# The second feed-forward product with u held in the array and 512 weight columns streamed

## The chip, the cores and the metric

The kernel runs on one core of one Trainium2 chip. The metric is the device time of one execution in microseconds (us). Matrix products run on TensorE (PE), elementwise work on VectorE (DVE), ScalarE (ACT) and GpSimd (POOL); SyncE (SP) and POOL issue most of the transfers. Each engine works through its own list of instructions in order and waits on semaphores; each transfer queue takes its transfers in order.

## The reference

One trunk layer on x of 512 rows (tokens) and 2048 columns, all float32. The part that matters here is its end:

```
h2 = rms_norm(x, norm2_w[l]) * (1.0 + scale2) + shift2
g, u = jnp.split(h2 @ w_ffn_in[l], 2, axis=-1)
x = x + gate2 * ((jax.nn.silu(g) * u) @ w_ffn_out[l])
```

`w_ffn_in` is 2048 x 11264 and `w_ffn_out` 5632 x 2048. Below, u is the 512 x 5632 result of `silu(g) * u`, and the second product is u times `w_ffn_out`.

## The kernel before

Every float32 product is made of three products of rounded parts (high times high, high times low, low times high), summed in PSUM. The two feed-forward products also save one multiplication in eight: a 2 x 2 block product is made of seven products of block sums instead of eight. So u is stored in memory (`u_fm`) as 22 row pairs, each with seven blocks, as high and low parts.

The second product runs over the 5632 inner rows in chunks of 8, 8 and 6 pairs (`CHUNKS`). For each chunk the seven u blocks of its pairs are loaded to `mov` (one slot of 1792 KB for each pair, by POOL, `load_mov`), and for each of four groups of 512 output columns (`OG`) there is one unit for each pair. A unit loads 512 KB of `w_ffn_out` to one of four buffers `w_raw` (SP, L628), DVE forms the four sums of weight blocks (`w_sum`), ACT and DVE make the high and low parts (`w_slot`, three of them), and PE runs 42 matmuls (L998 to L1001): seven products, two halves of 128 output columns, three parts each. The weights are stationary (`lhsT`), and 256 columns of u (tokens) move. The seven sums of a group stand in seven banks of PSUM; after the group's last unit ACT and DVE combine them (`evict`, L1361 to L1883) and DVE adds them to the output kept as columns by rows (`y_grp`, `accumulate`, L1908), which is loaded and stored by POOL between chunks. In the last chunk PE turns the finished output around (`turn_block`, L970), ACT copies it to `out_st` (L1392), and SP stores it.

The first feed-forward product runs ahead of this on the same engines, with 22 column groups of eight units; a group's u is formed by DVE and ACT (`u_product`, `u_high`, `u_low`) and stored by POOL. The slots of `mov` hold its moving operand until its last group is through, so slot s is loaded with u once unit s of that last group is done.

The kernel's order is written out by hand: one loop over units (or steps) for each engine, with semaphores between them.

## Time and profile before

| | |
|---|---|
| time, three runs | 2654.57, 2655.45, 2657.51 us (median 2655.45) |
| span of the profiled execution | 2652.6 us |
| PE busy | 2624.4 us, 99% of the span |
| DVE, ACT, POOL busy | 74%, 40%, 8% |
| transfers | 487.70 MB, mean 184 GB/s |

The profiled execution has no time of its own among the three; its span runs from the first to the last instruction and lies 2.85 us under the median. Busy shares are means over stages with different limits. A matmul's listed duration holds the time in the array's pipeline, so the distance from one matmul's start to the next tells the pace, not the duration.

### The profile page before, as it was taken

How to read it: one execution, taken by the hardware profiler on the slowest of the kernel's cores; microseconds unless marked ns; L12 is line 12 of the kernel's file. 1: busy time of each engine (PE TensorE's matmuls, PEld its weight loads, DVE VectorE, ACT ScalarE, POOL GpSimd, SP SyncE). 2: the span in 40 equal slices, each digit the busy share in tenths (PEclk: the TensorE clock that was granted, in tenths of full speed). 3: DMA queues.
4: the chain of work that ended last, by engine and by line, in shares of the span. 5: the costliest groups of instructions: out<-in, count | busy, mean ns of one | idle time of the engine just before them, and what ended most of it. 6: DMA issues, size and time to landing. Idle time of an engine off the chain costs nothing.

```text
span 2652.6 us, 44421 instructions
## 1 busy us (share of the span) xinstructions
PE 2624.4 (99%) x17076; PEld 2394.7 (90%) x17076; DVE 1967.8 (74%) x3102; ACT 1064.6 (40%) x1445; POOL 210.9 (8%) x228
## 2 busy tenths in 40 slices
PE   7999999999999999999999999999999999999999
PEld 7777888888888888888899999999999999999998
DVE  6878888843333467755568888888888889888896
ACT  5443333443333322222354444444444444334343
POOL 0000000010001111133000000000000010010100
PEclk9999999999999999999999999999999999999999
DMA  9967666533333367777434554554454469495763
GB/s 360 317 199 210 194 192 196 160 102 96 99 100 104 111 210 235 246 226 226 135 96 159 160 166 129 163 161 131 160 164 134 159 229 338 153 362 179 263 213 120
DMA packets 387484, 487.70 MB, mean 184 GB/s; under 512 B 18932, under 2 KB 314120, under 8 KB 386792
## 3 DMA queue, kind: packets, MB, share of 16 engines
q1 hardware_dynamic: 348912, 352.47, 42.3%
q0 software_dynamic: 32752, 126.75, 13.7%
q10 hardware_dynamic: 5640, 5.89, 0.6%
q8 instruction: 135, 2.21, 0.4%
q14 instruction: 45, 0.37, 0.0%
HBM read 415.32 MB, written 69.73 MB: 183 GB/s over the span
## 4 chain that ended last, share of the span: by engine, by line
PE 92%; DVE 3%; issue 1%; DMA 1%; SPq 1%; ACT 1%; DVEq 0%; ACTq 0%
PE bank L998 16%; PE bank L1001 16%; PE bank L1000 16%; PE bank L658 12%; PE bank L660 12%; PE bank L659 12%; PE bank L739 2%; PE bank L823 1%; DMA ramp_w<-in_w_ada 1%; PE bank L849 1%; SPq L551 1%; PE bank L812 1%; DVE ada_acc L1470 1%; PE bank L947 1%; PE bank L949 1%
## 5 line engine op out<-in xcount | busy, mean ns | idle before, releaser
L998 PE MATMUL bank<-mov,w_slot 128*128 128x256 f32 x3472 | 980.3, 282 | 0.8 <-ACT blocks L1361 0.8
L1001 PE MATMUL bank<-mov,w_slot 128*128 128x256 f32 x3472 | 978.9, 282 | 0.0
L1000 PE MATMUL bank<-mov,w_slot 128*128 128x256 f32 x3472 | 978.6, 282 | 0.0
L998 PEld LDWEIGHTS bank<-mov,w_slot 128*128 128x128 f32 x3472 | 661.7, 191 | 1.1 <-ACT blocks L1361 1.0
L1000 PEld LDWEIGHTS bank<-mov,w_slot 128*128 128x128 f32 x3472 | 662.1, 191 | 0.0
L1001 PEld LDWEIGHTS bank<-mov,w_slot 128*128 128x128 f32 x3472 | 661.6, 191 | 0.0
L658 PE MATMUL bank<-h_hi,w_hi 128*128 128x512 f32 x1248 | 492.6, 395 | 0.0
L660 PE MATMUL bank<-h_hi,w_lo 128*128 128x512 f32 x1248 | 486.9, 390 | 0.0
L659 PE MATMUL bank<-h_lo,w_hi 128*128 128x512 f32 x1248 | 485.8, 389 | 0.0
L1449 DVE TENSOR_TENSOR w_lo<-w_raw,w_hi 128x1024 fp32r<-128x1024 f32 x188 | 233.6, 1243 | 306.4 <-ACT w_hi L1028 306.0
L1300 ACT ACTIVATE w_slot<-w_raw 128x768 fp32r<-128x768 f32 x248 | 209.6, 845 | 542.3 <-PE bank L1001 537.8
L1028 ACT ACTIVATE w_hi<-w_raw 128x1024 fp32r<-128x1024 f32 x188 | 198.9, 1060 | 488.5 <-PE bank L660 379.6
L1780 DVE TENSOR_TENSOR w_slot<-w_raw,w_slot 128x768 fp32r<-128x768 f32 (+1 forms) x264 | 255.8, 969 | 178.4 <-ACT w_slot L1300 150.2
L1785 DVE TENSOR_TENSOR w_slot<-w_sum,w_slot 128x1024 fp32r<-128x1024 f32 x248 | 301.6, 1216 | 0.0
L660 PEld LDWEIGHTS bank<-h_hi,w_lo 128*128 128x128 f32 x1248 | 234.2, 188 | 49.8
L658 PEld LDWEIGHTS bank<-h_hi,w_hi 128*128 128x128 f32 x1248 | 234.5, 188 | 48.6 <-DVE w_lo L1449 1.4
L659 PEld LDWEIGHTS bank<-h_lo,w_hi 128*128 128x128 f32 x1248 | 234.5, 188 | 47.6
L1304 ACT ACTIVATE w_slot<-w_sum 128x1024 fp32r<-128x1024 f32 x248 | 259.7, 1047 | 28.2 <-DVE w_sum L1774 27.7
L1470 DVE SCALAR_TENSOR_TENSOR ada_acc<-w_raw,small_all,ada_acc 128x256 f32<-128x256 f32 x448 | 191.8, 486 | 13.1 <-DMA w_raw<-in_w_ada 13.1
L1762 DVE TENSOR_TENSOR w_sum<-w_raw 128x512 f32<-128x512 f32 x248 | 169.2, 682 | 6.8 <-DMA w_raw<-in_w_ffn_out 6.1
L1769 DVE TENSOR_TENSOR w_sum<-w_sum,w_raw 128x256 f32<-128x256 f32 x248 | 103.3, 417 | 0.0
L1774 DVE TENSOR_TENSOR w_sum<-w_sum,w_raw 128x256 f32<-128x256 f32 x248 | 103.2, 416 | 0.0
(264 smaller groups left out, 2778.5 us busy)
## 6 DMA issues: line engine op xcount, KB each, us to landing
w_raw<-in_w_ffn_in SPq DMA_DIRECT2D x352, 256.0 KB, 3.1
w_raw<-in_w_ada SPq DMA_DIRECT2D x128, 512.0 KB
w_raw<-in_w_ffn_out SPq DMA_DIRECT2D x88, 512.0 KB, 6.1
u_fm<-u_stage POOLq DMA_DIRECT2D x22, 1792.0 KB, 8.5
mov<-u_fm POOLq DMA_DIRECT2D x22, 1792.0 KB, 22.1
w_raw<-in_w_in SPq DMA_DIRECT2D x128, 256.0 KB
w_raw<-in_w_in SPq DMA_DIRECT2D x60, 512.0 KB
ramp_w<-in_w_ada SPq DMA_DIRECT2D x24, 1024.0 KB, 13.0
```

What stands on the lines that cost most here:

```text
L658: nc.tensor.matmul(bank[b][:], lhsT=whi[:, cols], rhs=xh, start=first_k, stop=False)
L659: nc.tensor.matmul(bank[b][:], lhsT=whi[:, cols], rhs=xl, start=False, stop=False)
L660: mm = nc.tensor.matmul(bank[b][:], lhsT=wlo[:, cols], rhs=xh, start=False, stop=last_k)
L998: nc.tensor.matmul(dst, lhsT=wh, rhs=xh, start=s == 0 and t == 0, stop=False, skip_group_check=True)
L1000: nc.tensor.matmul(dst, lhsT=wh, rhs=xl, start=False, stop=False, skip_group_check=True)
L1001: mm = nc.tensor.matmul(dst, lhsT=wl, rhs=xh, start=False, stop=last, skip_group_check=True)
L1300: nc.scalar.activation(blk(slot_hi(v), 0, 3), blk(e_raw_slot(v), 1, 3), ACT.Copy).then_inc(hi_p, 1)
L1304: nc.scalar.activation(blk(slot_hi(v), 3, 4), sums(v)[:], ACT.Copy).then_inc(hi_s, 1)
L1449: v.tensor_tensor(lo, raw, hi.bitcast(F32), ALU.subtract).then_inc(lo_done, 1)
L1470: v.scalar_tensor_tensor(out=acc, in0=wk, scalar=ck, in1=acc, op0=ALU.mult, op1=ALU.add).then_inc(ada_mac, 1)
L1780: nc.vector.tensor_tensor(blk(slot_lo(v), 0, n), blk(e_raw_slot(v), b, n), blk(slot_hi(v), 0, n).bitcast(F32), ALU.subtract).then_inc(lo_p, 1)
L1785: nc.vector.tensor_tensor(blk(slot_lo(v), 3, 4), sums(v)[:], blk(slot_hi(v), 3, 4).bitcast(F32), ALU.subtract).then_inc(lo_s, 1)
```

## The change

The second product is written anew. It has six groups: three chunks times two halves of 1024 output columns (`GROUPS`). A group has seven products, taken one after the other over all rows of the chunk (`PRODUCTS`), and each product has one step for two pairs: four steps in the first two chunks, three in the last (154 steps in all). In a step u is stationary (128 inner rows x 128 tokens) and 512 columns of weight move: two inner tiles, two token tiles and three parts make 12 matmuls. The weight operand of a product is made in place in step buffers: `xw` holds in turn b11, t, r and n; `yw` holds b12, then q; `zw` holds b22; `ww` holds b21 and has two buffers, the others four. ACT makes the high part in one of three ring buffers (`high_2`), DVE the low part (`low_2`), and DVE makes t, r, q and n (`form_t` and so on). The sums of several products stand in the same two banks: a finished one is copied or added to `y_t` before the next goes on adding to the bank. The output is now rows by columns; it is kept in `y_tm` between chunks, and in the last chunk POOL scales it by gate2 and adds the residual, which PE turns around.

```diff
+PRODUCTS = ((1, "b11", "a"), (3, "t", "c"), (5, "r", "a"), (2, "b21", "b"), (4, "q", "a"), (6, "b22", "c"), (0, "n", "a"))
+OG = D // (2 * S)
+STEPS = [(i, idx, d) for i in range(NG) for idx in range(7) for d in range(GROUPS[i][3])]
+RING2 = 3
...
+            def load_w(i, d, k, n, dst, got):
+
+                c, g, p0, steps = GROUPS[i]
+                t0, c0 = 2 * (p0 + 2 * d) + k, (2 * g + n) * S
+                sp.dma_start(two(dst), w_fo_k[:, t0:t0 + 3:2, c0:c0 + S]).then_inc(got, 16)
+
+            def load_b21(i, d):
+                m = S_BASE[i] + d
+                if m >= 2:
+                    before = (i, d - 2) if d >= 2 else (i - 1, GROUPS[i - 1][3] - 2 + d)
+                    sp.wait_ge(*formed(before[0], "n", before[1]))
+                elif m == 0:
+                    sp.wait_ge(u_stored, 16 * FG)
+                load_w(i, d, 1, 0, ww[m % 2], g_landed[m % 2])
...
+                if i == 0 and idx == 0:
+                    pe.wait_ge(mov_landed[2 * d], 16)
+                    pe.wait_ge(mov_landed[2 * d + 1], 16)
+                if i == 0 and idx == 1 and d == steps - 1:
+                    pe.wait_ge(mov_rest, 32)
+                pe.wait_ge(lo_p, NV + q + 1)
+                wh, wl = hi_ring[q % RING2], lo_ring[q % RING2]
+                for s in range(2):
+                    x = piece(2 * d + s, u_piece)
+                    for t in range(2):
+                        xh, xl = x[:, t * P:(t + 1) * P], x[:, HB + t * P:HB + (t + 1) * P]
...
+                        nc.tensor.matmul(dst, lhsT=xh, rhs=tile(wh, s), start=first, stop=False, skip_group_check=True)
+                        nc.tensor.matmul(dst, lhsT=xh, rhs=tile(wl, s), start=False, stop=False, skip_group_check=True)
+                        mm = nc.tensor.matmul(dst, lhsT=xl, rhs=tile(wh, s), start=False, stop=last, skip_group_check=True)
+                mm.then_inc(e_unit, 1)
...
+                if q >= RING2:
+                    act.wait_ge(e_unit, NV + q - RING2 + 1)
...
+                nc.scalar.activation(hi_ring[q % RING2][:], source[:], ACT.Copy).then_inc(hi_p, 1)
...
+            def form_n(i, d):
+                dve.wait_ge(lo_p, NV + step_no(i, 3, d) + 1)
+                v.tensor_tensor(xw[d][:], ww[(S_BASE[i] + d) % 2][:], xw[d][:], ALU.subtract).then_inc(sums_done, 1)
...
+                    v.tensor_tensor(tile(scaled, t), bank[pair(i, "a")[t]][:], g2, ALU.mult).then_inc(last_steps, 1)
+                dve.wait_ge(gated, gated_no(4 * NG - 1))
...
+                if idx == 3 and d:
+                    form_n(i, d - 1)
...
+            def load_first_mov(s):
+
+                pool.wait_ge(e_unit, NV - PAIRS + s + 1)
...
+                if s < PAIRS - 1:
+                    pool.dma_start(dst, src).then_inc(mov_landed[s], 16)
+                else:
+                    b = PRODUCTS[0][0]
+                    pool.dma_start(dst[:, b:b + 1], src[:, b:b + 1]).then_inc(mov_landed[s], 16)
...
+                pool.wait_ge(y_stored[r % 3], 16 * (r // 3))
+                if GROUPS[r // 4][0]:
+                    pool.dma_start(two(y_t[r % 3]), y_place(r, y_tm)).then_inc(y_landed[r % 3], 16)
...
+                pool.wait_ge(e_unit, NV + done_no(OG * c - 1, idx))
...
+                nc.gpsimd.tensor_tensor(y, y, g2b[:, n0:n0 + S][:, None, :].to_broadcast([P, 2, S]), ALU.mult
+                                        ).then_inc(gate_mul, 1)
+                pool.wait_ge(xt_copied, 2 * TB + m + 1)
+                pool.wait_ge(gate_mul, gated_no(r))
+                nc.gpsimd.tensor_tensor(y, y, two(x2t[m % 4]), ALU.add).then_inc(gated, 1)
```

Where PE starts the second product, the list before has this (`mov` holds u, the number behind `w_slot` is its buffer; each unit waits for its own slot of `mov`):

```order
L998 MATMUL bank<-mov,w_slot_93 128x256 [waits lo_s,ev_act,lo_p,mov_landed0]
L1000 MATMUL bank<-mov,w_slot_93 128x256
L1001 MATMUL bank<-mov,w_slot_93 128x256
L998 MATMUL bank<-mov,w_slot_93 128x256
L1000 MATMUL bank<-mov,w_slot_93 128x256
...
L998 MATMUL bank<-mov,w_slot_94 128x256 [waits lo_s,lo_p,mov_landed1]
```

and now it has this, at the same place, with the first matmul of each of the first four steps and what it waits for:

```order
L1177 MATMUL bank<-hi_ring_106,mov 128x512 [waits mov_landed1,lo_p,mov_landed0,ev_act]
L1178 MATMUL bank<-lo_ring_109,mov 128x512
L1179 MATMUL bank<-hi_ring_106,mov 128x512
...
L1177 MATMUL bank<-hi_ring_107,mov 128x512 [waits lo_p,mov_landed3,mov_landed2]
...
L1177 MATMUL bank<-hi_ring_108,mov 128x512 [waits lo_p,mov_landed5,mov_landed4]
...
L1177 MATMUL bank<-hi_ring_106,mov 128x512 [waits lo_p,mov_landed7,mov_landed6]
```

There are 1848 matmuls of 512 columns in the place of 3696 of 256, and all eight slots of `mov` are asked for within the first four steps, where before they were asked for within the first eight units.

On DVE, at the fourth product (b21) of the first group, the list now has this (`ww_104` and `ww_105` are the two buffers of `ww`; L2107 is `low_2`, L2126 `form_n`):

```order
L2107 TENSOR_TENSOR lo_ring_109<-ww_104,hi_ring_106 128x1024 [waits hi_p]
L2107 TENSOR_TENSOR lo_ring_110<-ww_105,hi_ring_107 128x1024 [waits hi_p]
L2126 TENSOR_TENSOR xw_92<-ww_104,xw_92 128x1024 [waits lo_p]
L2107 TENSOR_TENSOR lo_ring_111<-ww_104,hi_ring_108 128x1024 [waits hi_p]
L2126 TENSOR_TENSOR xw_93<-ww_105,xw_93 128x1024 [waits lo_p]
L2107 TENSOR_TENSOR lo_ring_109<-ww_105,hi_ring_106 128x1024 [waits hi_p]
L2126 TENSOR_TENSOR xw_94<-ww_104,xw_94 128x1024 [waits lo_p]
```

The third and the fourth step read the two buffers a second time, with one `form_n` ahead of each.

On SP, the loads around that place are now these (before, there was one load a unit to one of four `w_raw`):

```order
L717 DMA zw_101<-in_w_ffn_out 128x2x512
L717 DMA zw_102<-in_w_ffn_out 128x2x512 [waits u_ready]
L717 DMA zw_103<-in_w_ffn_out 128x2x512
L717 DMA ww_104<-in_w_ffn_out 128x2x512 [waits u_stored]
L717 DMA ww_105<-in_w_ffn_out 128x2x512
L717 DMA ww_104<-in_w_ffn_out 128x2x512 [waits sums_done]
L717 DMA ww_105<-in_w_ffn_out 128x2x512 [waits sums_done]
L717 DMA yw_96<-in_w_ffn_out 128x2x512 [waits lo_p]
```

The two loads that wait on `sums_done` are those of the third and the fourth step's b21; the semaphore is raised by `form_n`.

## Rows read from the trace of the kernel before

**Rows 1.** The page: busy time of the engines, share of the span, instructions.

```profile
PE 2624.4 (99%) x17076; PEld 2394.7 (90%) x17076; DVE 1967.8 (74%) x3102; ACT 1064.6 (40%) x1445; POOL 210.9 (8%) x228
```

**Rows 2.** A stretch: length, then PE, PEld, DVE, ACT, POOL busy, clock, transfer share, GB/s.

```profile
2200.00:2400.00 200.00, 200.00 (x1682) 200.00 (x1682) 171.25 (x274) 80.87 (x92) 16.10 (x19) 1.00 0.77 276
```

**Rows 3.** PE by time (start, duration): 512 columns, first and last of 19, then of 12.

```profile
1159.73 0.39 PE L660 MATMUL bank<-h_hi,w_lo 128*128 128x512 f32 x1
...
1163.81 0.39 PE L660 MATMUL bank<-h_hi,w_lo 128*128 128x512 f32 x1
...
1308.51 0.40 PE L955 MATMUL bank<-mov,w_slot 128*128 128x512 f32 x1
...
1311.08 0.39 PE L959 MATMUL bank<-mov,w_slot 128*128 128x512 f32 x1
```

**Rows 4.** POOL by time: the last three loads of mov for the first chunk.

```profile
2187.55 0.94 POOL L2101 DMA_DIRECT2D mov<-u_fm  x1 [3.86 <-PE bank L1001]
2192.48 0.94 POOL L2101 DMA_DIRECT2D mov<-u_fm  x1 [3.99 <-PE bank L1001]
2197.52 0.94 POOL L2101 DMA_DIRECT2D mov<-u_fm  x1 [4.10 <-PE bank L1001]
```

**Rows 5.** The first two of these, one stretch each: count, size, us from issue to landing.

```profile
mov<-u_fm POOLq DMA_DIRECT2D x1, 1792.0 KB, 25.5
mov<-u_fm POOLq DMA_DIRECT2D x1, 1792.0 KB, 27.0
```

**Rows 6.** Loads of w_ffn_out: 2528 to 2620, 2328 to 2329, 2483 to 2528 us.

```profile
w_raw<-in_w_ffn_out SPq DMA_DIRECT2D x17, 512.0 KB, 3.8
...
w_raw<-in_w_ffn_out SPq DMA_DIRECT2D x1, 512.0 KB, 8.4
...
w_raw<-in_w_ffn_out SPq DMA_DIRECT2D x8, 512.0 KB, 10.2
```

**Rows 7.** The chain in time order: one of 13 blocks of four transposes.

```profile
2567.84 0.44 PE bank L970 x4
```

**Rows 8.** Groups of instructions: busy us, mean ns of one, idle before.

```profile
L1304 ACT ACTIVATE w_slot<-w_sum 128x1024 fp32r<-128x1024 f32 x248 | 259.7, 1047 | 28.2 <-DVE w_sum L1774 27.7
L1785 DVE TENSOR_TENSOR w_slot<-w_sum,w_slot 128x1024 fp32r<-128x1024 f32 x248 | 301.6, 1216 | 0.0
L1896 DVE TENSOR_TENSOR u_stage<-blocks,u_stage 128x1792 fp32r<-128x1792 f32 x22 | 44.4, 2018 | 1.4 <-ACT u_stage L1385 1.4
L1863 DVE TENSOR_TENSOR blocks<-bank,blocks 128x512 f32<-128x512 f32 x32 | 21.9, 683 | 9.7 <-PE bank L1001 9.7
L2060 POOL TENSOR_TENSOR sumsq<-sumsq,sq 128x512 f32<-128x512 f32 x14 | 24.4, 1746 | 52.4 <-ACT sq L1321 51.8
```

**Rows 9.** The end by time, all engines.

```profile
2642.34 0.60 PE L970 MATMUL bank<-small_all,y_grp 128*128 128x128 f32 x4
2644.82 0.88 DVE L1908 SCALAR_TENSOR_TENSOR y_grp<-blocks,small_all,y_grp 128x256 f32<-128x256 f32 x2
2645.85 3.46 PE L970 MATMUL bank<-small_all,y_grp 128*128 128x128 f32 x16 [2.91 <-DVE y_grp L1908]
2649.35 0.60 ACT L1392 ACTIVATE out_st<-bank 128x512 f32<-128x512 f32 x1 [0.26 <-PE bank L970]
```

**Rows 10.** Other transfers of the whole span, median us to landing.

```profile
xr<-x_fm POOLq DMA_DIRECT2D x8, 512.0 KB, 7.3
y_fm<-x POOLq DMA_DIRECT2D x8, 512.0 KB, 4.4
```

**Rows 11.** Stretches with the granted clock (1.00 is 2.4 GHz), columns as in rows 2.

```profile
2644.00:2648.00 4.00, 2.08 (x11) 1.71 (x12) 3.08 (x7) 1.20 (x2) 0.00 (x0) 0.80 0.18 69
2648.00:2652.60 4.60, 1.31 (x7) 0.91 (x5) 0.00 (x0) 1.20 (x2) 0.00 (x0) 0.50 0.60 225
...
20.00:25.00 5.00, 3.52 (x17) 3.56 (x18) 4.30 (x9) 1.70 (x4) 0.00 (x0) 0.66 1.10 356
```

**Rows 12.** The same POOL line alone: shortest, median, longest ns.

```profile
L2060 POOL TENSOR_TENSOR sumsq<-sumsq,sq x14: 1285/1305/2345, 1142.8 to 1277.5; 128x512 f32<-128x512 f32 x14
```

More of the change, by code:

```diff
@@ L438, in raw_landed_at @@
         def raw_landed_at(v):
-            return sum(16 if UNITS[n][0] == 2 else 32 for n in range(v % RING, v + 1, RING))
+            return 32 * (v // RING + 1)
         def blk(t, n, k=1):
@@ L616, in _ @@
             split(E_R - 1)
-            for v, (part, g, s, steps, p, ch, n) in enumerate(UNITS):
+            for v, (part, g, s, steps) in enumerate(UNITS):
                 if v >= RING:
@@ new lines, in begin_y @@
+            def begin_y(i, idx):
+                if GROUPS[i][0] or idx >= 3:
+                    return
+                r = 4 * i + (0, 1, 2)[idx]
+                act.wait_ge(e_unit, NV + done_no(i, idx))
+                if r >= 3:
+                    act.wait_ge(y_stored[r % 3], 16 * (r // 3))
+                elif r:
+                    act.wait_ge(u_stored, 16 * FG)
+                for t in range(2):
+                    nc.scalar.activation(tile(y_t[r % 3], t), bank[pair(i, PRODUCTS[idx][2])[t]][:], ACT.Copy
+                                         ).then_inc(ev_act, 1)
@@ L1394, in _, with copy_residual @@
+            def copy_residual(i, e):
+                m = 4 * (i - NG + OG) + e
+                act.wait_ge(x_turned, 4 * TB + m + 1)
+                if m >= 4:
+                    act.wait_ge(gated, m - 3)
+                for t in range(2):
+                    op = nc.scalar.activation(tile(x2t[m % 4], t), bank[PAIR_A[(i + 1) % 2][t]][:], ACT.Copy)
+                op.then_inc(xt_copied, 1)
             high_p(1)
@@ L1415, in _ @@
                     high_s(w + 2)
-                if ends(w) is not None:
-                    evict(ends(w))
                 g = ends(w - 1)
@@ L1423, in _ @@
                     u_high(g)
-                part, g, s, steps, p, ch, n = UNITS[w]
-                if w >= 1 and ch == len(CHUNKS) - 1:
-                    pn, ps = UNITS[w - 1][6], UNITS[w - 1][2]
-                    if UNITS[w - 1][5] == ch and pn > 0 and ps >= 2:
-                        copy_out((pn - 1) * TB + ps - 2, 7)
-            copy_out((OG - 1) * TB - 1, 7)
-            for tb in TAIL:
-                copy_out((OG - 1) * TB + tb, (7, 0, 5, 1)[tb])
+                if w == NV - 2:
+                    high_2(0)
+                if w == NV - 1:
+                    high_2(1)
+                    high_2(2)
+                if ends(w) is not None:
+                    evict(ends(w))
+            for q, (i, idx, d) in enumerate(STEPS):
+                if q >= RING2:
+                    high_2(q)
+                if q == RING2:
+                    silu(FG - 1)
+                if q == RING2 + 3:
+                    u_high(FG - 1)
+                if d == 2 and (idx or i):
+                    begin_y(*((i, idx - 1) if idx else (i - 1, 6)))
+                if GROUPS[i][0] == LAST_C and d == 0 and idx >= 3:
+                    copy_residual(i, idx - 3)
         @block.vector
@@ L1971, in _ @@
                     u_low(g)
+            for q, (i, idx, d) in enumerate(STEPS):
+                last_d = GROUPS[i][3] - 1
+                if q >= RING2:
+                    low_2(q)
+                if q == RING2:
+                    u_product(FG - 1)
+                    form_t(0, 0)
+                    form_t(0, 1)
+                if q == RING2 + 1:
+                    dve.wait_ge(u_mul, 2 * FG)
+                    comb_first(b0, u_comb, 3 * (FG - 1))
+                if idx == 0 and d and q >= RING2:
+                    form_t(i, d - 1)
+                if idx == 1:
+                    if d == 0:
+                        form_t(i, last_d)
+                    else:
+                        form_r(i, d - 1)
+                if q == RING2 + 1:
+                    comb_second(b0, u_comb, 3 * (FG - 1))
+                if q == RING2 + 2:
+                    comb_third(b0, u_comb, 3 * (FG - 1))
+                if q == RING2 + 3:
+                    u_low(FG - 1)
+                if idx == 2:
+                    if d == 0:
+                        form_r(i, last_d)
+                    form_q(i, d)
+                if idx == 3 and d:
+                    form_n(i, d - 1)
+                if idx == 4 and d == 0:
+                    form_n(i, last_d)
+                if d == 2 and (idx or i):
+                    add_y(*((i, idx - 1) if idx else (i - 1, 6)))
+            add_last()
         @block.gpsimd
```

433 lines of the change are left out of this document (300 added, 133 removed).

## The prediction, made before the changed kernel ran

> **What bounds the kernel now.** I read the page first: PE is busy for 99% of the span [rows 1]. A mean says little of the stretch that is changed, so next the stretches: in the second product PE never stops, and issues 1682 matmuls in 200 us, one every 118.9 ns, with DVE at 86% and transfers well short of full [rows 2]. So this stretch is set by PE's pace alone, and nothing that waits there now is on the path. The change can win on that pace, and lose wherever PE comes to wait. Then PE by time where 512 columns move, for the new pace [rows 3]; POOL by time and the landings, for what PE will ask for early [rows 4, 5]; and the weight loads, quiet and crowded [rows 6].
>
> **The pace.** Before: 22 pairs x 4 column groups x 42 = 3696 matmuls x 118.9 ns = 439.5 us. After: 154 steps x 12 = 1848 matmuls of 512 columns. The trace has two such paces: 18 distances in 4.08 us, 0.227 us each, and 11 in 2.57 us, 0.234 us each [rows 3]. I take 0.230, between: 425.0 us, 2.76 us a step. **-14.4 us**, bounds -20.6 (0.2267) and -7.8 (0.2336).
>
> The Trainium skill (TensorE: Matmul & The Clock Gate, "Back-to-back issue gap") puts an isolated matmul at N/2.4 + 2.5 ns, an estimate of 109.2 ns at 256 columns and 215.8 at 512. By it halving the number would save only 3696 x 109.2 - 1848 x 215.8 ns = 4.8 us, and the time would be 2722 us. The row at 256 columns does not agree (118.9), so the sum goes by rows.
>
> Transposes: before the last product ends there are 12 blocks of four at 0.44 us [rows 7], 5.3 us; after, 64 transposes (the residual), 16 x 0.44 = 7.0. **+1.8 us.**
>
> **The first steps.** Slots of `mov` come free as before, one a unit, the last at 2197.5 us, when the second product starts [rows 4]. Slot 5 landed at 2187.55 + 25.5 = 2213.1, slot 6 at 2192.48 + 27.0 = 2219.5 [rows 4, 5]. Before, slot 5 was used in the sixth unit, 25 us after the start, and the lateness was hidden. Now the third step asks for slots 4 and 5 at 2197.5 + 2 x 2.76 = 2203.0: it waits 10.0 us. The fourth wants slots 6 and 7 at 2215.8; of slot 7 one block of seven goes first, some 0.9 us behind slot 6 (a seventh of the 6.4 us between the landings of 5 and 6), so 2220.4: 4.6 us. The bytes ahead of them are the same, and the weight loads beside them about as many. **+14.6 us**, bounds 8 and 17.
>
> The last u group is then still being made. `u_low` stands on DVE behind the low part of the seventh step, which starts at 2220.4 + 3 x 2.76 = 2228.7: with `form_r` (1.2) and itself (2.0 [rows 8]) u is ready near 2232. Only then may the third `zw` load start (3.8 to 8.4 us [rows 6], the store of u runs beside it), then `form_r` and low part (2.4): 2238 to 2243. PE wants that product's first step at 2220.4 + 5 x 2.76 = 2234.2. **+5 us**, bounds 0 and 9.
>
> **The second use of the two b21 buffers.** This is the largest term. With three ring buffers the high part of a step can start only when PE ends the step three before it, so weights are ready less than two steps ahead. Step 3 of product b21 needs buffer 0 again, which is free only after `form_n` of step 1; that stands behind the low part of step 2. Set 0 at the start of step 1 of this product. The high part of step 2 starts at -2.76. A hand-over costs 0.15 us (DVE ends at 2644.82 + 0.88 = 2645.70, PE starts at 2645.85 [rows 9]). High part 1.05, low part 1.22, `form_n` 1.22 [rows 8] with three hand-overs: 1.2. Load 3.8 (quiet, [rows 6]): 5.0. High and low with three hand-overs: 7.7. PE wants it at 5.5: 2.2 us of wait. Step 4 is worse: its `form_n` stands behind the low part of step 3, which has just waited. From there 1.22 + 3.8 + 1.05 + 1.22 and four hand-overs, 7.9 us, ends at 15.4; PE wants it at 7.7 + 2.76 = 10.5: 5.0 us. Together 7.2 us in a quiet group of four steps. Nothing covers it: ACT and DVE stand in the same queue, and the next product's parts come behind.
>
> Four groups have four steps. In two of them (the last of chunks 0 and 1) POOL loads one block of `mov` after each product, so the first reload runs beside a 2 MB load: 8.4 us, not 3.8 [rows 6], and 11.8 us for the group. The two groups of three steps reload once, with 0.9 us of transposes as slack: 1.3 each. 2 x 7.2 + 2 x 11.8 + 2 x 1.3 = **+40.6 us**. Bounds: 26, with landings of 3.5; 58, with 10.2 for both reloads of the crowded groups [rows 6].
>
> **The smaller ones.** The first residual of the last chunk is loaded by POOL behind the last store of y, which POOL waits for: evicted 4.1 us after the product's end (high, low, two adds of 0.68 [rows 8], hand-overs), stored in 4.4 at least [rows 10] and more behind a 1.5 MB `mov` load, say 8, then 7.3 for the load [rows 10] behind 1 MB of gate2: some 20 to 21 us, where PE wants it after 6 x 2.76 = 16.6. **+4 us**, bounds 0 and 9.
>
> The clock: after PE's 2.91 us of idleness at the end [rows 9] the granted clock is 0.80 and then 0.50, its 1.2 GHz level; 0.66 stands in 20 to 25 us [rows 11], a loss of 5 x 0.34 = 1.7 us. Seven of the new waits that PE resumes from are longer than 2.91 us (two at the start, four at step 4, one residual). **+3 us**, bounds 0 and 7 x 1.7 = 12.
>
> The end: before, 2652.6 - 2642.3 = 10.3 us lie behind the last product [rows 9]. After, DVE has four operations of 0.68 and three hand-overs, and the store 2.65 (2649.95 to 2652.6 [rows 9]): 5.8. But POOL scales and adds the last four pieces at two operations of 1024 each. A 512 one takes 1.29 to 1.75 us [rows 8, 12], so a piece takes 5.1 to 7.0. From the fourth product's end: evicted at 4.1, piece one 11.1, stored and waited for 15.7, piece two 22.7 and its issue 23.4, pieces four and three 37.4, store 41.8, at 7.0. PE ends at 9 x 2.76 + 1.8 = 26.6. So 15.2 us behind it, or 7.7 at 5.1. **+2 us**, bounds -4.5 and +14 (at 2.35 us).
>
> DVE itself keeps up: a product has at most 4 x 2 x 1.22 + 1.22 + 1.37 = 12.3 us against PE's 11.0, and the lighter ones behind it have 6 to 10. The matmuls' columns are as many as before.
>
> **The sum.** -14.4 + 1.8 + 14.6 + 5 + 40.6 + 4 + 3 + 2 = +56.6 us on the span of 2652.6: 2709.2. The median of the runs lies 2.85 above the span, so **2712 us**.
>
> **Rivals.** *The b21 waits don't bind.* If the reload landed by the time it is asked for (the chain above at a load under 1.6 us for step 3, and nearly none for step 4), the 40.6 and the clock's 3 fall away or shrink to the order of the rest: 2712 - 41 - 2 = 2669, still slower by the first steps. For it: DVE's `form_n` could come earlier than I count if the ring ran deeper. Against: the quiet loads have a median of 3.8 us [rows 6], and the list has `form_n` behind the low part that waits. Chance 0.10.
>
> *All transfers come in time, faster than before.* The losses are all waits on transfers. If they stay under 10.6 us together (the pace -14.4, transposes and end +3.8), the kernel is not slower; with none, 2655.5 - 10.6 = 2645. It needs slot 5 landed at 2203 and not at 2213, and the reloads as above. For it: the weight bytes are the same as before and the crowd at the start has the same loads of `mov`. Against: both landings are measured rows of the same loads in the same order [rows 5]. Chance 0.05.
>
> *POOL and the crowd take more.* POOL's operations at the longest row (2.35 us [rows 12]), both reloads crowded, and the clock low after each wait: 2712 + 12 + 17 + 9 = 2750. For it: POOL's mean row is well over its median, so it is slowed at times. Against: the second reload comes after the `mov` load has landed. Chance 0.13.
>
> **Chances and range.** The forecast has 0.72. Its own range, from the bounds of the b21 term (26 to 58) and of the first steps, is 2685 to 2740. The range 2676 to 2746 leaves out most of the first two rivals and part of the third, about 2 in 10. A measurement of this kernel tells about 0.2%, 5 us, from no change: faster 0.04, within 0.02, slower 0.94.
>
> **What would show it.** In the profile after: 1848 matmuls 0.227 to 0.234 us apart inside a step; PE waiting at the third and fourth step for `mov` loads, 15 us in all; PE idle at steps 3 and 4 of product b21 in each of four groups, ended by DVE's low part, which waits on ACT, which waits on a load to `ww`; about 2 and 5 us where it is quiet. POOL's last output store after DVE's last. I am wrong if PE is busy through those steps, if the loads to `mov` land in half the time, or if the pace is 0.237 or more.

## The result, and the profile after

The changed kernel takes **2726.9 us** (median of 4 runs, 2724.9 to 2727.9) against 2655.3 for the kernel before in the same session: a ratio of **1.0267, 95% interval 1.0255 to 1.0280**. The forecast was 2712, between 2676 and 2746. The profiled execution has a span of 2724.6 us where that of before has 2652.6: **+72.0 us** to account for, where the sum of the prediction was +56.6.

The page of the changed kernel, its busy times and the chain that ended last:

```profile
PE 2631.8 (97%) x15228; PEld 2312.6 (85%) x15228; DVE 1936.7 (71%) x2798; ACT 1056.9 (39%) x1411; POOL 277.6 (10%) x275
...
PE 82%; DMA 6%; DVE 5%; issue 2%; ACT 1%; POOL 1%; SPq 1%; DVEq 0%; POOLq 0%; ACTq 0%
```

Beside [rows 1], PE fell from 99 to 97% of a longer span: it now stands still for about 93 us of the span, not 28. Where it does not stand, it has the forecast pace. The same columns as [rows 2], of a stretch of the second product in which nothing was late:

```profile
2280.00:2330.00 50.00, 50.00 (x218) 40.77 (x217) 38.01 (x36) 21.05 (x22) 3.98 (x5) 1.00 0.59 195
```

Next PE's waits over the second product (total us, times, longest):

```profile
PE bank L1177 <- DVE lo_ring L2107: 31.9, 14, 5.5
PE bank L1150 <- DMA x2f<-y_fm: 11.6, 1, 11.6
PE bank L1177 <- issue: 10.5, 1, 10.5
PE bank L1177 <- DMA mov<-u_fm: 3.0, 1, 3.0
PE bank L1150 <- DVE y_t L2149: 1.2, 1, 1.2
```

These 58 us are the waits themselves. The rest of the loss is that PE restarts slowly. To split all of it I took every distance between PE's starts from the second product's first matmul (2197.62 us) to its last (2712.15 us): 1712 of the 1847 are normal, 0.2306 us each; what a distance has above that is either a wait, put down to its place, or a slow matmul of up to 0.43 us, put down to the clock.

| term, us | predicted | measured |
|---|---|---|
| pace, 1848 matmuls | -14.4 | -13.4 |
| transposes | +1.8 | +1.0 |
| first steps, `mov` loads | +14.6 | +13.8 |
| last u group and `zw` | +5 | +2.2 |
| b21, reloads of `ww` | +40.6 | +27.9 |
| first residual of the last chunk | +4 | +11.8 |
| low clock | +3 | +21.1 |
| DVE slowed by POOL in the last chunk | none | +5.6 |
| behind the last matmul | +2 | +1.9 |
| sum | +56.6 | +71.9 |

Now the places. **The first steps** are as forecast: PE by time (start, duration, the wait in brackets) and, against [rows 4, 5], the landings of slots 5 and 6, issued at 2188.12 and 2193.05 us.

```profile
2213.76 0.76 PE L1177 MATMUL bank<-hi_ring,mov 128*128 128x512 f32 x1 [10.51 <-issue]
2221.72 0.77 PE L1177 MATMUL bank<-hi_ring,mov 128*128 128x512 f32 x1 [2.98 <-DMA mov<-u_fm]
...
2238.73 0.47 PE L1177 MATMUL bank<-hi_ring,mov 128*128 128x512 f32 x1 [1.51 <-DVE lo_ring L2107]
```

```profile
mov<-u_fm POOLq DMA_DIRECT2D x1, 1792.0 KB, 25.5
...
mov<-u_fm POOLq DMA_DIRECT2D x1, 1792.0 KB, 27.7
```

The first wait is labelled "issue", because the profile shows no releaser for it; it ends at 2213.76, and slot 5 lands at 2188.12 + 25.5 = 2213.6. That is how a label without a name is resolved: by the landing that coincides. The third row is the first step of the third product, for which the last u group's `zw` loads are wanted.

**Product b21 of the first group**, DVE, ACT and PE by time:

```profile
2250.38 1.22 DVE L2126 TENSOR_TENSOR xw<-ww,xw 128x1024 f32<-128x1024 f32 x1
2256.42 1.23 DVE L2107 TENSOR_TENSOR lo_ring<-ww,hi_ring 128x1024 fp32r<-128x1024 f32 x1 [4.82 <-ACT hi_ring L1569]
2257.56 1.22 DVE L2126 TENSOR_TENSOR xw<-ww,xw 128x1024 f32<-128x1024 f32 x1
2263.72 1.22 DVE L2107 TENSOR_TENSOR lo_ring<-ww,hi_ring 128x1024 fp32r<-128x1024 f32 x1 [4.94 <-ACT hi_ring L1569]
```

```profile
2255.32 1.06 ACT L1569 ACTIVATE hi_ring<-ww 128x1024 fp32r<-128x1024 f32 x1 [6.12 <-DMA ww<-in_w_ffn_out]
...
2262.63 1.06 ACT L1569 ACTIVATE hi_ring<-ww 128x1024 fp32r<-128x1024 f32 x1 [5.28 <-DMA ww<-in_w_ffn_out]
```

```profile
2257.70 0.50 PE L1177 MATMUL bank<-hi_ring,mov 128*128 128x512 f32 x1 [1.58 <-DVE lo_ring L2107]
2265.00 0.50 PE L1177 MATMUL bank<-hi_ring,mov 128*128 128x512 f32 x1 [4.23 <-DVE lo_ring L2107]
```

Read it as the chain of the prediction: the difference that frees the buffer at 2250.38, 1.22 long; the load until 2255.3; high part, low part; PE at 2257.70. The load took 3.7 us, as a quiet one in [rows 6]. Then the second link, which stands behind that low part: 2257.56 to 2265.00, 7.4 us, while PE has 2.8 us of work. Both waits are there, in the order and at the steps foreseen.

**The residual.** POOL by time around the start of the last chunk, and PE's first transposes. PE reaches them at 2579.4, six steps of 2.76 us into the chunk, which so begins near 2562.8.

```profile
2570.86 0.72 POOL L2412 DMA_DIRECT2D y_t<-y_tm  x1 [11.36 <-DMA y_tm<-y_t]
2571.57 0.85 POOL L2419 DMA_DIRECT2D mov<-u_fm  x1
2572.41 0.71 POOL L2468 DMA_DIRECT2D y_tm<-y_t  x1
2581.90 0.72 POOL L2412 DMA_DIRECT2D y_t<-y_tm  x1 [8.77 <-DMA y_tm<-y_t]
2582.61 0.58 POOL L2455 DMA_DIRECT2D g2b<-g_row  x1
2583.18 1.51 POOL L2430 DMA_DIRECT2D x2f<-y_fm  x2
```

```profile
2591.16 1.94 PE L1150 MATMUL bank<-small_all,x2f 128*128 128x128 f32 x8 [11.62 <-DMA x2f<-y_fm]
```

**DVE against POOL**, in the last chunk, DVE by time and then POOL:

```profile
2646.06 1.28 DVE L2149 TENSOR_TENSOR y_t<-bank,y_t 128x512 f32<-128x512 f32 x2
2647.26 4.08 DVE L2107 TENSOR_TENSOR lo_ring<-xw,hi_ring 128x1024 fp32r<-128x1024 f32 x1
2651.27 3.38 DVE L2113 TENSOR_TENSOR xw<-yw,xw 128x1024 f32<-128x1024 f32 x1
```

```profile
2647.89 2.37 POOL L2445 TENSOR_TENSOR y_t<-y_t,g2b 128x1024 f32<-128x1024 f32 x1
2650.41 3.17 POOL L2449 TENSOR_TENSOR y_t<-y_t,x2t 128x1024 f32<-128x1024 f32 x1
```

A low part that takes 1.2 us elsewhere takes 4.1 here, the next difference 3.4; the first ends 1.1 us after POOL's first operation, the second 1.1 us after POOL's second. PE waits 2.8 us for it. At another place of the last chunk it is POOL that is held up, 3.3 us for the operation that took 2.4 above, while DVE's keeps its 1.2:

```profile
2618.65 1.21 DVE L2107 TENSOR_TENSOR lo_ring<-zw,hi_ring 128x1024 fp32r<-128x1024 f32 x1
```

```profile
2618.82 3.31 POOL L2445 TENSOR_TENSOR y_t<-y_t,g2b 128x1024 f32<-128x1024 f32 x1 [13.66 <-DVE y_t L2149]
```

**The end** shows the same pair, DVE's last additions (512 columns, two inputs in SBUF) and POOL's last operation, where [rows 8] have 0.68 us for one such operation from a bank:

```profile
2713.88 5.56 DVE L2163 TENSOR_TENSOR y_t<-scaled,y_t 128x512 f32<-128x512 f32 x2
```

```profile
2716.29 2.60 POOL L2449 TENSOR_TENSOR y_t<-y_t,x2t 128x1024 f32<-128x1024 f32 x1
```

What ends last is POOL's store of this piece, as forecast; it is issued at 2719.19 us and lands 3.7 us later, 1.4 us after DVE's last store:

```profile
2719.19 0.75 POOL L2474 DMA_DIRECT2D out<-y_t  x1 [0.30 <-POOL y_t L2449]
```

So the tail behind the last matmul is 12.2 us, beside 10.3 in [rows 9].

**The clock**, stretches behind three waits (columns as in [rows 11]; the granted clock is the third number from the end):

```profile
2213.76:2218.35 4.59, 4.59 (x11) 3.62 (x12) 1.56 (x2) 0.00 (x0) 0.00 (x0) 0.53 1.03 385
2346.95:2352.20 5.25, 4.96 (x12) 3.62 (x12) 1.08 (x1) 0.38 (x1) 0.00 (x0) 0.60 0.30 100
2591.00:2595.50 4.50, 4.34 (x15) 3.79 (x16) 0.00 (x0) 0.00 (x0) 0.75 (x1) 0.50 0.19 54
```

The level is 1.2 GHz, and a matmul there takes 0.43 us, not 0.23. The step that begins at 2346.95 takes 4.8 us in all, not 2.76.

### The profile page after: what moved, and what is told of

It is laid out like the page before. It is cut to its first block, busy times and chain, and to the rows that moved or that the text cites. A ratio compares the mean times of both kernels' runs of the same rounds, so it can differ in the third digit from the quotient of the medians.

```text
span 2724.6 us, 40311 instructions
## 1 busy us (share of the span) xinstructions
PE 2631.8 (97%) x15228; PEld 2312.6 (85%) x15228; DVE 1936.7 (71%) x2798; ACT 1056.9 (39%) x1411; POOL 277.6 (10%) x275
## 3 DMA queue, kind: packets, MB, share of 16 engines
q0 software_dynamic: 34304, 131.48, 13.8%
## 4 chain that ended last, share of the span: by engine, by line
PE 82%; DMA 6%; DVE 5%; issue 2%; ACT 1%; POOL 1%; SPq 1%; DVEq 0%; POOLq 0%; ACTq 0%
PE bank L784 12%; PE bank L786 12%; PE bank L785 12%; PE bank L1111 10%; PE bank L1114 10%; PE bank L1113 10%; PE bank L1177 3%; PE bank L1178 3%; PE bank L1179 3%; PE bank L865 2%; DMA ww<-in_w_ffn_out 2%; DMA y_tm<-y_t 1%; PE bank L949 1%; DVE lo_ring L2107 1%; DMA mov<-u_fm 1%
## 5 line engine op out<-in xcount | busy, mean ns | idle before, releaser
L1111 PE MATMUL bank<-mov,w_slot 128*128 128x256 f32 x2240 | 632.0, 282 | 0.8 <-ACT blocks L1530 0.8
L1114 PE MATMUL bank<-mov,w_slot 128*128 128x256 f32 x2240 | 631.6, 282 | 0.0
L1113 PE MATMUL bank<-mov,w_slot 128*128 128x256 f32 x2240 | 631.5, 282 | 0.0
L1111 PEld LDWEIGHTS bank<-mov,w_slot 128*128 128x128 f32 x2240 | 426.9, 191 | 1.1 <-ACT blocks L1530 1.0
L1113 PEld LDWEIGHTS bank<-mov,w_slot 128*128 128x128 f32 x2240 | 427.2, 191 | 0.0
L1114 PEld LDWEIGHTS bank<-mov,w_slot 128*128 128x128 f32 x2240 | 426.9, 191 | 0.0
L1177 PE MATMUL bank<-hi_ring,mov 128*128 128x512 f32 x616 | 252.1, 409 | 45.4 <-DVE lo_ring L2107 31.9
L1990 DVE TENSOR_TENSOR w_slot<-w_raw,w_slot 128x768 fp32r<-128x768 f32 (+1 forms) x176 | 171.9, 977 | 124.3 <-ACT w_slot L1469 96.1
L1469 ACT ACTIVATE w_slot<-w_raw 128x768 fp32r<-128x768 f32 x160 | 135.1, 844 | 319.5 <-PE bank L1114 314.9
L1178 PE MATMUL bank<-lo_ring,mov 128*128 128x512 f32 x616 | 249.3, 405 | 0.0
L1179 PE MATMUL bank<-hi_ring,mov 128*128 128x512 f32 x616 | 248.2, 403 | 0.0
L1680 DVE SCALAR_TENSOR_TENSOR ada_acc<-w_raw,small_all,ada_acc 128x256 f32<-128x256 f32 x448 | 191.7, 485 | 13.3 <-DMA w_raw<-in_w_ada 13.3
L1995 DVE TENSOR_TENSOR w_slot<-w_sum,w_slot 128x1024 fp32r<-128x1024 f32 x160 | 194.6, 1216 | 0.0
L1177 PEld LDWEIGHTS bank<-hi_ring,mov 128*128 128x128 f32 x616 | 120.4, 195 | 79.3 <-DVE lo_ring L2107 32.7
```

The costliest lines, as they stand in the source:

```text
L1111: nc.tensor.matmul(dst, lhsT=wh, rhs=xh, start=s == 0 and t == 0, stop=False, skip_group_check=True)
L1113: nc.tensor.matmul(dst, lhsT=wh, rhs=xl, start=False, stop=False, skip_group_check=True)
L1114: mm = nc.tensor.matmul(dst, lhsT=wl, rhs=xh, start=False, stop=last, skip_group_check=True)
L1177: nc.tensor.matmul(dst, lhsT=xh, rhs=tile(wh, s), start=first, stop=False, skip_group_check=True)
L1178: nc.tensor.matmul(dst, lhsT=xh, rhs=tile(wl, s), start=False, stop=False, skip_group_check=True)
L1179: mm = nc.tensor.matmul(dst, lhsT=xl, rhs=tile(wh, s), start=False, stop=last, skip_group_check=True)
```

## The experiments

The kernel before was timed again in each session: 2655.3 us beside experiments 1 to 4, 2655.9 beside 5 and 6, 2655.5 beside 7 and 8, 2655.4 beside 9. Experiments 1 to 4 each change the changed kernel; 5 puts the first three together, and 6 to 9 each build on the one before.

**1. The difference in its own step's place.** Theory: the b21 waits come from `form_n` standing behind the next low part. Rival: the loads to `ww` are late by themselves.

```diff
-                if idx == 3 and d:
-                    form_n(i, d - 1)
-                if idx == 4 and d == 0:
-                    form_n(i, last_d)
+                if idx == 3:
+                    form_n(i, d)
```

> Only the order of DVE's list is changed: each form_n stands right behind the low part of its own step, one step earlier than in the changed kernel. My theory: PE's waits at steps 3 and 4 of product b21 (27.9 us in all in the changed kernel) come from that order, since the load to ww can start only when form_n is done; one step earlier, step 4's load no longer stands behind step 3's wait. The waits then fall to about 5 us, what is left being beside the loads of mov, and the low clock behind them (about 10 us) to about 2: 2690 to 2702 us. Rival: the loads themselves are too slow or start late on their queue, whatever DVE does: the waits stay within 5 us of 27.9, and the time at 2720 to 2728.

Measured: 2699.4 us, 1.0168 (1.0151 to 1.0185). PE's waits between 2250 and 2530 us, the changed kernel first, then this one:

```profile
PE bank L1177 <- DVE lo_ring L2107: 24.0, 8, 5.5
```

```profile
PE bank L1177 <- DVE lo_ring L2107: 6.4, 3, 3.0
```

27.6 us are gained. The profiled runs lie 30.2 us apart: 18.3 of waits in the four-step groups, 9.6 of low clock (20.3 to 10.7) and 2.1 at the tail. The theory holds, and two positions in a list of DVE's work were worth over a third of the loss. What is left there are the reloads beside a `mov` load.

**2. The blocks of `mov` in the order of use.** Theory: PE asks at its third step for slots of which it needs one block in seven. Rival: the bytes are the same, and the time of the queues decides.

```diff
-                if s < PAIRS - 1:
+                b = PRODUCTS[0][0]
+                if s < PAIRS // 2:
...
                     pool.dma_start(dst[:, b:b + 1], src[:, b:b + 1]).then_inc(mov_landed[s], 16)
-                    for k in range(b):
-                        pool.dma_start(dst[:, k:k + 1], src[:, k:k + 1]).then_inc(mov_rest, 16)
-                    pool.dma_start(dst[:, b + 1:BLOCKS], src[:, b + 1:BLOCKS]).then_inc(mov_rest, 16)
...
+            for idx in range(1, 7):
+                b = PRODUCTS[idx][0]
+                pool.dma_start(half[:, :, b, :], u_fm[PAIRS // 2:PAIRS, b].rearrange("s p n -> p s n")).then_inc(mov_part[idx], 16)
             store_u(FG - 1)
```

> For slots 4 to 7 of mov only the first product's block is loaded as each slot comes free; the other six blocks follow, four slots at a time, in the order of the products. My theory: the 13.8 us that PE waits in the first product are bytes that stand ahead of the one block it needs. The wait falls to 0 to 3 us, with its 3.5 us of low clock; some of it comes back at the next products, where u of the last group and the weight loads are late (up to 5 us): 2710 to 2717 us. Rival: the weight loads and the last group's u hold the first two products as much as mov does, and the wait only moves: 2722 to 2728 us.

Measured: 2718.9 us, 1.0242 (1.0225 to 1.0259): 8.0 less than the changed kernel, between the two. The waits at the third and fourth step, 13.8 us, are gone. But new ones, of 2.2, 1.7, 1.3, 2.7 and 3.5 us, stand in the next two products; of the first 45 us PE loses 11.4 instead of 16.0. DVE's waits there:

```profile
DVE xw L2119 <- DMA zw<-in_w_ffn_out: 6.6, 3, 3.9
DVE xw L2114 <- DMA yw<-in_w_ffn_out: 3.2, 2, 1.9
```

The weights of the second and third operand are late too, and the wait for `mov` had covered them. So the theory has the cause and the rival has part of the size.

**3. The residual ahead of the next y.** Theory: two loads stand on POOL behind a wait that they don't need.

```diff
-                if c == LAST_C and n == 0:
-                    pool.wait_ge(g2_moved, 16)
-                    pool.wait_ge(lo_p, NV + step_no(i - 1, 6, 3) + 1)
-                    pool.dma_start(g2b[:], g2_row.to_broadcast([P, D])).then_inc(g2_moved, 16)
-                    load_residual(0)
-                    load_residual(1)
...
+                    if r == 4 * (NG - OG) - 1:
+                        pool.wait_ge(g2_moved, 16)
+                        pool.wait_ge(lo_p, NV + step_no(i, 6, 3) + 1)
+                        load_residual(0)
+                        load_residual(1)
+                        pool.dma_start(g2b[:], g2_row.to_broadcast([P, D])).then_inc(g2_moved, 16)
                     load_y(r + 3)
```

> The first two loads of the residual stand on POOL's list ahead of the wait for the last store of y (and ahead of the load of gate2). My theory: the 11.8 us that PE waits for the first residual are that store's time, some 9 us, and gate2's load: the wait falls to 0 to 3 us, and 2 us of low clock with it: 2713 to 2718 us. Rival: the transfers themselves are the limit at this place (the last block of mov is in the same queue), the load lands at nearly the same time: 2722 to 2728 us.

Measured: 2719.7 us, 1.0243 (1.0226 to 1.0260), 7.2 less. PE's first transposes by time:

```profile
2583.33 1.07 PE L1150 MATMUL bank<-small_all,x2f 128*128 128x128 f32 x8 [2.88 <-DMA x2f<-y_fm]
```

The loads are issued at 2572.74 instead of 2583.18, and the wait is 2.9, not 11.6. The wait is the theory's; the time lies 2 us above its range, as the low clock did not fall (20.3 and 21.3). 3 us stay: the loads still follow a store that is itself late, and take 10.4 us there, beside the last block of `mov`, where they took 7.9.

**4. POOL's operations cut to four columns of 512**, so that gate2 and the residual are left out of the other columns. Theory: POOL slows DVE in the last chunk, and holds the end.

```diff
-                nc.gpsimd.tensor_tensor(y, y, g2b[:, n0:n0 + S][:, None, :].to_broadcast([P, 2, S]), ALU.mult
+                few = y[:, :, 0:4]
+                nc.gpsimd.tensor_tensor(few, few, g2b[:, n0:n0 + 4][:, None, :].to_broadcast([P, 2, 4]), ALU.mult
...
-                nc.gpsimd.tensor_tensor(y, y, two(x2t[m % 4]), ALU.add).then_inc(gated, 1)
+                nc.gpsimd.tensor_tensor(few, few, two(x2t[m % 4])[:, :, 0:4], ALU.add).then_inc(gated, 1)
```

> POOL scales and adds only 4 of each 512 columns in the last chunk; the other columns of the output lack gate2 and the residual. My theory: POOL's two-input operations hold up DVE's operations with both inputs in SBUF (2.8 us where they take 0.68, 3.1 where they take 1.22), and through them PE. Without them these take their usual time, PE's waits in the last group shrink by about 5 us with 3 us of low clock, and what lies behind the last product falls from 12.2 to about 6 us: 2710 to 2717 us. Rival: DVE is slow there for another reason, and only POOL's last store comes earlier: 2722 to 2726 us.

Measured: 2712.0 us, 1.0215 (1.0198 to 1.0232), 14.9 less. The same group of DVE's low parts after 2600 us, the changed kernel and this one (shortest, median, longest ns):

```profile
L2107 DVE TENSOR_TENSOR lo_ring<-xw,hi_ring x15: 1210/1226/4085, 2627.7 to 2705.5; 128x1024 fp32r<-128x1024 f32 x15
```

```profile
L2107 DVE TENSOR_TENSOR lo_ring<-xw,hi_ring x15: 1209/1225/1226, 2627.9 to 2696.6; 128x1024 fp32r<-128x1024 f32 x15
```

With POOL all but silent the longest falls from 4.1 to 1.23 us, and DVE's own list is the same. The tail behind the last matmul falls from 12.2 to 5.3 us, PE's waits in the last chunk by 5.8.

**5. The three repairs together.** Do the gains add, or is one wait the cover of another?

> All three repairs together: the b21 difference formed behind its own step's low part, slots 4 to 7 of mov loaded block by block, the first residuals and the gate row loaded ahead of the next y. Theory (the losses are separate waits at separate places, each with its own low-clock tail): the gains add, 27.6 + 8.0 + 7.2 us off the changed kernel's 2726.9, so 2684 us, between 2679 and 2690; what is left over the kernel before is then POOL against DVE in the last chunk (15), the u group's own DVE work in the first steps (9) and the rest of the residual wait, less the pace. Rival (a wait removed at one place is cover for another, and DVE becomes the bound): less than two thirds of the sum, 2698 or more. In the profile PE's waits for DVE's low parts, for residuals and for mov blocks together fall from 58 us in the changed kernel to under 25.

Measured: 2683.7 us, 1.0107 (1.0090 to 1.0124), where the sum of the three gains gives 2684. They add. PE's waits for DVE are 26.8 us and for the residual 3.1, 30 in all and not under 25, but 8.1 us of low clock are left of 20.3.

**6. DVE scales.** The gate row's multiplication goes to DVE for seven of the last eight pieces.

```diff
-                nc.gpsimd.tensor_tensor(y, y, g2b[:, n0:n0 + S][:, None, :].to_broadcast([P, 2, S]), ALU.mult
-                                        ).then_inc(gate_mul, 1)
...
+            def scale_y(i, idx):
...
+                dve.wait_ge(*evicted(i, idx))
...
+                v.tensor_tensor(y, y, g2b[:, n0:n0 + S][:, None, :].to_broadcast([P, 2, S]), ALU.mult).then_inc(gate_mul, 1)
```

> The three repairs, and POOL's multiplication by the gate row in the last chunk done by DVE instead for seven of eight pieces, so that POOL keeps the residual's addition alone. Theory (POOL's two-input operations slow DVE's operations that read two SBUF inputs, and that is what PE waits for in the last chunk): with about half of POOL's operations gone, half of the 15 us goes; DVE gets 7 x 1.22 us that it has room for in groups of 58 us at 80 to 85% busy. 2676 us, between 2671 and 2681, which is 4 to 12 under the kernel with the three repairs alone. Rival (DVE's own work is the limit in the last chunk, whatever POOL does): the seven operations cost what they take, 8 us slower than the three repairs alone, 2692; within 3 us of it would say that both hold in part. In the profile the two-input DVE operations of the last chunk take 2.8 us less often; near 1.2 us each where only DVE's own work stands.

Measured: 2671.5 us, 1.0062 (1.0045 to 1.0079), 12.2 less: a little more than the theory's far end. DVE does seven operations more and PE waits less for it. The waits of the last chunk fall from 9.6 to 4.0 us, and the tail from 10.1 to 7.4.

**7. Three transfers in another place.**

```diff
             for idx in range(1, 7):
+                if idx > 2:
+                    pool.wait_ge(lo_p, NV + step_no(0, idx - 2, 1) + 1)
...
-            store_u(FG - 1)
+                if idx == 3:
+                    store_u(FG - 1)
...
                 pool.wait_ge(e_unit, NV + done_no(OG * c - 1, idx))
+                if idx == 2:
+                    pool.wait_ge(lo_p, NV + step_no(OG * c - 1, 3, 3) + 1)
...
+                    if i == NG - OG - 1 and idx == 6:
+                        pool.wait_ge(lo_p, NV + step_no(i, 6, 3) + 1)
+                        load_residual(0)
+                        load_residual(1)
                     if n == OG - 1 and c < LAST_C:
                         load_mov(c + 1, idx)
```

> The kernel with the three repairs and DVE's scaling, with three of POOL's transfers put later or earlier and nothing else: the blocks of mov's slots 4 to 7 for products 4 to 7 are loaded one product at a time instead of all at the start; the mov block of product 3 of the next chunk is loaded behind the last low part of product b21 instead of beside its reloads; the first residuals go ahead of the mov block of product 7. Theory (what is left of PE's waits outside the last chunk are transfers that share the queues' time with transfers nobody wants yet): at the start 9 us of waits fall to about 4, the b21 waits of the two crowded groups with their low-clock tails from 10 us to 2, the residual with its tail from 5 to 1; 17 us less, 2654 us, between 2650 and 2661, at the time of the kernel before. Rival (the bytes are the same and collide wherever they go, or DVE is the bound at the start): a third of it, 2664 to 2670.

The store of the last u group moves too: it stood behind all the block loads and now stands behind the third.

Measured: 2665.3 us, 1.0037 (1.0024 to 1.0051): 6.2 less, where 17 were expected; the rival's number. Its reason is not quite the rival's, as the parts show: the residual's wait is gone (3.8 to 0), the start has 2.9 us less of waits, and those of the crowded groups fell from 2.8 and 3.0 us to nothing and 0.7. But at b21 of the first group, beside the block loads put there, 4.7 us of waits stand where there was 0.9.

**8. The residual's addition on DVE too.**

```diff
+                dve.wait_ge(gate_mul, m + 1)
+                dve.wait_ge(xt_copied, 2 * TB + m + 1)
+                v.tensor_tensor(y, y, two(x2t[m % 4]), ALU.add).then_inc(gated, 1)
```

> As c3_order, and the residual's addition of seven of the eight last pieces on DVE too, so that POOL has two operations left. Theory (what PE still waits for in the last chunk, 5 us, is DVE slowed by POOL): 2 to 5 us less than c3_order. Rival (DVE is full): a group of the last chunk has 21 low parts, 12 differences and sums, 14 additions from the banks and 4 scalings, 25.6 + 14.6 + 9.5 + 4.9 = 54.6 us, and with 4 more additions 59.5 of PE's 61.5; PE then waits for DVE where its work bunches, and the time is 2 to 6 us more. In the profile the two-input operations of DVE take 1.2 us each throughout under both; what tells is the number and length of PE's waits for the low parts after 2600 us.

Measured: 2660.9 us, 1.0022 (1.0013 to 1.0031), 4.5 less than the kernel of 7. DVE is not too full; the last chunk's waits fall from 4.3 to 1.2 us. The new waits of the first group are still there:

```profile
2241.79 0.47 PE L1178 MATMUL bank<-hi_ring,mov 128*128 128x512 f32 x1 [0.56 <-DVE lo_ring L2108]
2249.26 0.47 PE L1178 MATMUL bank<-hi_ring,mov 128*128 128x512 f32 x1 [1.77 <-DVE lo_ring L2108]
2255.76 0.80 PE L1178 MATMUL bank<-hi_ring,mov 128*128 128x512 f32 x1 [3.46 <-DVE lo_ring L2108]
```

**9. The block loads off the reloads.**

```diff
-                if idx > 2:
-                    pool.wait_ge(lo_p, NV + step_no(0, idx - 2, 1) + 1)
+                if idx > 1:
+                    pool.wait_ge(lo_p, NV + step_no(0, *((0, 2), (1, 0), (1, 3), (3, 3), (3, 3))[idx - 2]) + 1)
```

> As c4_dve_all, with the block loads of mov's slots 4 to 7 placed once more: the block of product 3 is asked for after the second low part rather than at the start, those of products 4 and 5 earlier, and those of products 6 and 7 behind the last low part of product b21 of the first group instead of beside its reloads. In c4_dve_all PE waits 2.2 + 3.9 + 0.6 us at steps 3 and 4 of that product and has 1.6 us of low clock behind them, which c1_three did not have there. Theory (the block loads that were put later collided with the reloads of ww): those 8 us fall to 1 or 2, and 1 us comes at the start, 2654 us, between 2651 and 2657, level with the kernel before at 2655.5. Rival (the first group's reloads are late for another reason, the store of the last u group or the first store of y): 2659 to 2662 again.

Measured: 2654.5 us, 0.9998 (0.9989 to 1.0007): level with the kernel before. The page and PE's waits over the second product:

```profile
PE 2613.3 (99%) x15228; PEld 2300.6 (87%) x15228; DVE 1936.6 (73%) x2812; ACT 1057.6 (40%) x1411; POOL 241.5 (9%) x265
```

```profile
PE bank L1178 <- DVE lo_ring L2108: 9.7, 9, 2.9
```

The three waits above are gone. The second product's matmuls are those of the changed kernel, all of them; what differs is the order of transfers and of DVE's work, and 14 operations that went from POOL to DVE. By the same count as above (waits by place, then low clock, then what lies behind the last matmul, us; the b21 waits of the last chunk, 2.7 us in the changed kernel, stand here under the last chunk, and 0.8 us of slow transposes under the residual and not under the clock):

| kernel | first 45 us | b21, four-step groups | residual | last chunk | low clock | tail |
|---|---|---|---|---|---|---|
| changed | 16.0 | 25.2 | 12.6 | 8.3 | 20.3 | 12.2 |
| 1 forms | 16.0 | 6.9 | 12.2 | 8.7 | 10.7 | 10.1 |
| 2 blocks | 11.4 | 26.2 | 11.2 | 7.7 | 18.6 | 12.2 |
| 3 residual | 15.2 | 25.6 | 3.1 | 8.6 | 21.3 | 12.3 |
| 4 POOL light | 16.0 | 25.9 | 13.0 | 2.5 | 15.2 | 5.3 |
| 5 three | 11.1 | 7.9 | 3.8 | 9.6 | 8.1 | 10.1 |
| 6 DVE scales | 10.1 | 6.7 | 3.8 | 4.0 | 8.0 | 7.4 |
| 7 order | 7.2 | 6.2 | 0.0 | 4.3 | 6.9 | 7.5 |
| 8 DVE all | 8.5 | 7.7 | 0.0 | 1.2 | 5.0 | 6.3 |
| 9 last | 7.9 | 1.9 | 0.0 | 1.4 | 5.2 | 6.3 |

The new product's pace alone is 13.4 us better than before. The last kernel gives that back in 16.4 us of waits and low clock, and is 4 us better at the tail.

## Why the prediction was right, and where its terms were not

The mechanism and the sign were right, the time lies 15 us above the forecast and inside its range. That it lies so near is luck: the b21 term was 13 us too large while three others were 32 us too small.

**Pace, first steps, transposes, end: as sized**, each within 1 us. They were worked out from durations of the same kind of instruction, or from the landing of the same load. At the end a part is luck: the bounds there ran from -4.5 to +14, as no row had a POOL operation of 1024 columns. The Trainium skill's isolated gap (TensorE: Matmul & The Clock Gate, "Back-to-back issue gap"), an estimate of 215.8 ns for 512 columns, is below what the trace shows again: 230.6 ns.

**b21: 27.9, not 40.6.** The chain was right link by link; three sizes were off. Of the 12.7 us, 10.3 lie in the two crowded groups (13.3 for 23.6) and 2.4 in the two quiet ones (12.0 for 14.4). Hand-overs were counted at 0.15 us each and are about 0.05 (DVE's low part ends at 2257.65, PE starts at 2257.70), and one DVE operation starts 0.1 us before the one ahead of it ends: 7.3 us for the chain from one difference to PE, not 7.9. The second crowded group lost 2.5 + 2.7 us, less than a quiet group's 1.7 + 4.4 or 1.6 + 4.3. Its first reload was hardly slowed, though a `mov` load had been issued 0.3 us ahead of it; in the first crowded group, where the `mov` load was 0.5 us ahead, it was. These are the two reloads, first group first; why they differ is open:

```profile
ww<-in_w_ffn_out SPq DMA_DIRECT2D x1, 512.0 KB, 7.8
ww<-in_w_ffn_out SPq DMA_DIRECT2D x1, 512.0 KB, 4.6
```

And step 4's wait is shorter where step 3 itself runs at the low clock: in the first crowded group step 3 waited 5.6 us, then took 4.8 instead of 2.76, and step 4 waited only 2.4. That part of the term moved to the clock's.

**The clock: 21.1, not 3, and beyond its bound of 12.** This is the step that failed most. The price of a wait was near, 1.7 us for a measured 1.5 to 2.1; the count was not. I let only seven waits over 2.91 us count, since that was the one wait at whose end the rows of before showed the low level, and +3 stands for less than two of them. In the changed kernel ten waits from 2.4 to 11.8 us are each followed by 6 to 8 matmuls at 0.43 us; an eleventh such stretch, at 2665, stands behind waits of 1.2 and 1.0 us with transposes between them. A bound counted from a single row was no bound. That the waits cause it is shown by experiments 1 and 9: take them away, and the low clock goes from 20.3 to 10.7 and to 5.2 us. But the length of a wait does not tell it alone. In experiment 1 PE resumes at 2340.27 us behind a wait of 3.0 us at the full clock, and at 2498.60 us behind one of 2.9 us at the low level; what decides is open:

```profile
2340.27:2345.00 4.73, 4.73 (x21) 3.86 (x21) 4.00 (x4) 1.65 (x2) 0.88 (x1) 1.00 0.24 70
2498.60:2503.50 4.90, 4.90 (x14) 3.87 (x15) 3.48 (x3) 0.79 (x2) 0.00 (x0) 0.65 0.26 79
```

**The residual: 11.8, not 4.** I began the chain with the store of product 7 being issued 4.1 us after its end. It is issued 9.6 us after it (2572.41), because POOL stood until 2570.86 at the load of y before, which waited for the store before that. From that store POOL went on 9.5 us later, for which I had 8. So a wait that was on POOL's queue already was left out; experiment 3 removes the last one of the chain and 7 the rest.

**DVE slowed by POOL** was not a term; the third rival had POOL slow for itself only. It is 5.6 us of waits, its low clock, and part of the tail.

**The last u group: 2.2, not 5.** The step's weights were ready at 2238.7, inside the 2238 to 2243 that I had worked out; but PE came for them at 2237.05 and not at 2234.2, having lost 3.5 us to the low clock by then. Experiment 2 shows the other side: with the wait for `mov` taken away, the lateness of `yw` and `zw` comes out.

Of the rivals, the first two did not take place: the b21 waits bind, the transfers are late. Of the third one condition did, the low clock behind the waits, which it had at 9 us more than the sum and which is 18 more; POOL's operations did not take as long as in its longest row, and in neither crowded group were both reloads slow. Of the 72 us that the experiments took back, 16.7 came from work moved from POOL to DVE and the rest from order. What stays open is the 7.9 us in the first 45 us of the last kernel, where DVE waits for `yw` and `zw` while the `mov` loads are under way; no kernel here gave those loads another place.

## What to carry to other kernels

When a change halves the number of instructions on the bound engine, count first how far ahead of it the work runs: here a ring of three steps and two weight buffers left less than two steps, and every late link of a chain of four engines came out at PE. Price a wait on PE as the wait and its restart, from rows where PE resumed, and list which waits vanish into others before they are added up. And look at the place of a buffer's last reader in its engine's list: one operation put one place earlier brought 27 us here, more than twice the change's whole gain in pace.
